# A second buffer for the left-over channels, earlier x loads, and y loads on another queue, in a bidirectional encoder layer

## The chip, the cores and the metric

The kernel runs on one core of one Trainium2 chip. TensorE (PE) multiplies matrices, VectorE (DVE), ScalarE (ACT) and GpSimd (POOL) do the elementwise work, and SyncE (SP) and ACT issue the DMAs. The metric is device time in microseconds (us), the median of several executions.

## The reference

One encoder layer is applied to two sequences, 1024 and 512 tokens of 1024 features, all in float32. Cut to what matters:

```python
proj = x @ w_in + b_in
u_lru, g_lru, q, k, v, gate_lru, gate_attn = jnp.split(proj, SPLIT_IDX, axis=-1)
u = depthwise_conv(u_lru, w_lru_conv, b_lru_conv, LRU_CONV_PAD)         # 4 taps, 1280 channels
h_fwd = rg_lru_scan(u, ...); h_bwd = flip(rg_lru_scan(flip(u), ...))    # gates by 8 blocks of 160 channels
y_lru = ((h_fwd + h_bwd) * gelu(g_lru)) @ w_lru_out
y_attn = windowed_gqa(q, k, v, rel_table, sink) @ w_attn_out            # window 128, relative bias
mix = (sigmoid(gate_lru) * y_lru + sigmoid(gate_attn) * y_attn) @ w_o + b_o
x = layer_norm(ALPHA * x + mix)
hu = depthwise_conv(x @ w_up + b_up, ...); val, gt = split(hu)
out = layer_norm(ALPHA * x + (gelu(gt) * val) @ w_down + b_down)
```

## The kernel before

The five engines run programs that are written out by hand and meet at semaphores. The long sequence (q = 0, T = 1024) goes first, then the short one (q = 1, T = 512). Each goes through the phases `lru`, `attn`, the products `y_lru`, `y_attn` and `w_o`, and `mlp`.

Every product is computed in float32 by three passes: each operand is split into a rounded head and a tail (XH and XL, W with two halves), and head by head, head by tail and tail by head are added (L794, L851, L944). A *slab* is a set of 128 output features of a weight matrix. For q = 0, SP loads each slab raw, POOL splits it (L678, L679), and SP saves the split slab to DRAM; there are two slots, so the split of a slab waits until PE has ended the one before last. For q = 1, SP fetches the saved slabs into four slots.

**Start.** ACT issues the DMAs of the constants and then of x (four of 1 MB, L1175). PE makes the rows of the relative bias by eight products of `rel_tab` and `onehot` (L821), ACT copies them out (L1195) and stores them, DVE makes the decay constants (L1565 to L1594), ACT makes the heads of x (L1180) and DVE its tails (L1584), and PE begins the first projection, 48 matmuls.

**lru.** The 1280 channels are eight blocks of 160: 128 channels of their own, and 32 left over. Four blocks' left-over channels make up a *rest tile*; there is one for each half (h = 0, 1), and they share the buffer `ur`. Block by block PE projects and multiplies by the gates (L851, and L854 for the left-over channels, which stand in `u_stack`). ACT takes the results out of PSUM (L1210, L1274), and exponentials, squares and roots follow (L1246 to L1260). DVE convolves (L1609), splits (L1618, L1619) and runs the two scans (L1639). At the half, the gates of block 4 need the second rest tile, convolved, split and moved to `u_stack` by three small DMAs.

**attn.** PE alternates scores (L927), slabs of the mixture gates (L944), transposes (L964) and products with the values (L977). ACT makes the exponentials (L1360), copies the transposed probabilities (PTH, L1378), and DVE makes their tails (PTL, L1755). When the last mixture slab is through, X is free, and ACT issues 16 DMAs that load y, the result of `lru`, into it (L1409); the last two of ten feature tiles (YR) are loaded after the phase's end (L1419).

**y products.** Eight slabs of `y_lru` (ten feature tiles each, 60 matmuls for q = 0, 30 for q = 1), then eight of `y_attn`. DVE multiplies each with its gate (L1779, L1786); ACT stores the product of `y_lru` to DRAM (L1441) and loads it back (L1451), and DVE adds it (L1788). The gates come from DRAM two at a time (L1422) and pass a sigmoid (L1434); a gate's load is issued when the product two before it has been taken.

## Time and profile before

| | |
|---|---|
| median of 3 runs | 2828.35 us (2826.54 to 2830.27) |
| the profiled execution's own time | 2825.69 us |
| its span, from the first to the last instruction | 2823.9 us |
| PE busy | 2689.8 us, 95% |
| DVE, ACT, POOL busy | 53%, 27%, 23% |
| mean granted TensorE clock | 0.981 |

The span lies 1.8 us under the execution's own time, and that is 2.7 us under the median. In the rows below, times are us from the span's start. A number in brackets behind an instruction is the time that its engine sat idle before it, with what ended it.

### The profile page before, as it was taken

How to read it: one execution, taken by the hardware profiler on the slowest of the kernel's cores; microseconds unless marked ns; L12 is line 12 of the kernel's file. 1: busy time of each engine (PE TensorE's matmuls, PEld its weight loads, DVE VectorE, ACT ScalarE, POOL GpSimd, SP SyncE). 2: the span in 40 equal slices, each digit the busy share in tenths (PEclk: the TensorE clock that was granted, in tenths of full speed). 3: DMA queues.
4: the chain of work that ended last, by engine and by line, in shares of the span. 5: the costliest groups of instructions: out<-in, count | busy, mean ns of one | idle time of the engine just before them, and what ended most of it. 6: DMA issues, size and time to landing. Idle time of an engine off the chain costs nothing.

```text
span 2823.9 us, 32102 instructions
## 1 busy us (share of the span) xinstructions
PE 2689.8 (95%) x11912; PEld 2209.5 (78%) x11912; DVE 1496.6 (53%) x1756; ACT 773.3 (27%) x1058; POOL 654.4 (23%) x332
## 2 busy tenths in 40 slices
PE   7997999999799999999999999988999899999998
PEld 5876778888588877888888888866778677788886
DVE  4799864434402647745446463567642304744445
ACT  3676623303210022010101011148831201311112
POOL 2553632232123522334343332400000000000000
PEclk9998999999899999999999999999999999999999
DMA  5555644444796743434343433456656694644454
GB/s 217 173 193 183 211 175 157 160 164 152 263 340 236 287 144 151 134 134 144 141 182 133 181 134 134 176 179 224 231 172 230 232 371 173 229 179 178 179 201 170
DMA packets 176568, 539.98 MB, mean 191 GB/s; under 512 B 14086, under 2 KB 40966, under 8 KB 174408
## 3 DMA queue, kind: packets, MB, share of 16 engines
q1 hardware_dynamic: 111552, 416.72, 41.2%
q10 hardware_dynamic: 64904, 121.75, 12.2%
q8 instruction: 74, 1.21, 0.2%
q14 instruction: 38, 0.31, 0.0%
HBM read 311.12 MB, written 216.27 MB: 187 GB/s over the span
## 4 chain that ended last, share of the span: by engine, by line
PE 79%; DVE 9%; DMA 6%; ACT 4%; ACTq 2%; issue 1%; DVEq 0%; SPq 0%
PE ps L794 46%; PE ps L1101 11%; PE ps L944 8%; PE ps L1022 4%; PE ps L851 3%; DMA gate_in<-gate_dram 2%; PE ps L977 2%; PE ps L927 2%; DMA W<-w_split 1%; PE ps L964 1%; PE ps L854 1%; ACTq L1409 1%; DMA yl_dram<-tau 1%; PE ps L1090 1%; DVE tau L1639 1%
## 5 line engine op out<-in xcount | busy, mean ns | idle before, releaser
L794 PE MATMUL ps<-XH,W 128*128 128x512 f32 x4224 | 1208.2, 392 | 22.0 <-DVE small L1929 8.6
L794 PEld LDWEIGHTS ps<-XH,W 128*128 128x128 f32 x4224 | 798.4, 189 | 198.4 <-issue 14.6
L794 PE MATMUL ps<-XL,W 128*128 128x512 f32 x2112 | 712.0, 391 | 0.0
L794 PEld LDWEIGHTS ps<-XL,W 128*128 128x128 f32 x2112 | 399.7, 189 | 83.2
L1101 PE MATMUL ps<-W,HH 128*128 128x512 f32 x1152 | 310.6, 389 | 1.6 <-DVE HL L1881 1.5
L1101 PEld LDWEIGHTS ps<-W,HH 128*128 128x128 f32 x1152 | 216.0, 188 | 47.5 <-DVE HL L1881 1.9
L678 POOL TENSOR_SCALAR W<-raw 128x1024 fp32r<-128x1024 f32 (+2 forms) x72 | 90.0, 1251 | 612.4 <-PE ps L794 291.0
L944 PE MATMUL ps<-XH,W 128*128 128x512 f32 x672 | 216.4, 393 | 0.0
L744 POOL TENSOR_SCALAR W<-raw 128x1024 fp32r<-128x1024 f32 x72 | 86.4, 1200 | 536.2 <-PE ps L794 223.5
L679 POOL TENSOR_TENSOR W<-raw,W 128x1024 fp32r<-128x1024 f32 (+2 forms) x72 | 207.3, 2879 | 6.0
L745 POOL TENSOR_TENSOR W<-raw,W 128x1024 fp32r<-128x1024 f32 x72 | 190.9, 2651 | 6.0
L1101 PE MATMUL ps<-W,HL 128*128 128x512 f32 x576 | 177.4, 389 | 0.0
L1893 DVE TENSOR_TENSOR acc<-ps,acc 128x1024 f32<-128x1024 f32 x60 | 73.5, 1225 | 162.9 <-PE ps L1101 159.0
L944 PEld LDWEIGHTS ps<-XH,W 128*128 128x128 f32 x672 | 126.2, 188 | 25.4
L944 PE MATMUL ps<-XL,W 128*128 128x512 f32 x336 | 131.1, 390 | 0.0
L1511 ACT ACTIVATE g_raw<-ps,cols 128x1024 f32<-128x1024 f32 (+1 forms) x48 | 43.4, 905 | 314.0 <-PE ps L794 310.0
L1868 DVE TENSOR_SCALAR v_conv<-v_raw,cols 128x1024 f32<-128x1024 f32 (+1 forms) x48 | 51.1, 1065 | 145.7 <-ACT v_raw L1511 144.4
L1101 PEld LDWEIGHTS ps<-W,HL 128*128 128x128 f32 x576 | 108.1, 188 | 22.5
L1868 DVE TENSOR_SCALAR g_conv<-g_raw,cols 128x1024 f32<-128x1024 f32 (+1 forms) x48 | 49.0, 1022 | 138.9 <-ACT g_raw L1511 137.5
L794 PE MATMUL ps<-ATH,W 128*128 128x512 f32 x384 | 110.0, 393 | 4.7 <-DVE gate_in L1786 4.0
L851 PE MATMUL ps<-u_head,W 128*128 128x512 f32 x240 | 85.8, 412 | 29.4 <-DMA u_stack<-ur_head 23.5
L1511 ACT ACT_TABLE_LOAD x12 | 15.4, 1283 | 343.8 <-PE ps L794 335.4
(189 smaller groups left out, 3396.2 us busy)
## 6 DMA issues: line engine op xcount, KB each, us to landing
w_split<-W SPq DMA_DIRECT2D x131, 1024.0 KB, 6.4
W<-w_split SPq DMA_DIRECT2D x130, 1024.0 KB, 6.8
raw<-w_mlp SPq DMA_DIRECT2D x72, 512.0 KB, 4.5
raw<-w_qkv_mix SPq DMA_DIRECT2D x28, 512.0 KB, 4.0
w_split<-W SPq DMA_DIRECT2D x8, 1280.0 KB, 11.5
W<-w_split SPq DMA_DIRECT2D x8, 1280.0 KB, 6.9
gate_dram<-mix_out ACTq DMA_DIRECT2D x16, 512.0 KB, 2.7
gate_in<-gate_dram ACTq DMA_DIRECT2D x16, 512.0 KB, 6.1
```

Of the source, the lines that this page charges most:

```text
L678: order(pool.tensor_scalar(half(0, slot, 0)[:, 0:width], raw[slot][:, 0:width], 1.0, 1.0, ALU.mult, ALU.mult))
L679: return pool.tensor_tensor(half(0, slot, 1)[:, 0:width], raw[slot][:, 0:width], half(0, slot, 0)[:, 0:width].bitcast(F32), ALU.subtract)
L744: order(pool.tensor_scalar(half(0, slot, 0)[:, 0:D_MODEL], raw[n % 2][:, 0:D_MODEL], 1.0, 1.0, ALU.mult, ALU.mult))
L745: pool.tensor_tensor(half(0, slot, 1)[:, 0:D_MODEL], raw[n % 2][:, 0:D_MODEL], half(0, slot, 0)[:, 0:D_MODEL].bitcast(F32), ALU.subtract). ...
L794: last = nc.tensor.matmul(bank(group, c), lhs(wl, k), rhs(xl, k, c), start=(k == 0 and n == 0), stop=(k == nk - 1 and n == 2))
L851: nc.tensor.matmul(ps[:, first + c, :], w[wl][:, m * P:(m + 1) * P], ut[xl][:, c * CH:(c + 1) * CH], start=(i == 0), stop=False)
L944: last = nc.tensor.matmul(ps[:, 2 + side, :], half(q, slot_of(q, "attn", slab), wl)[:, k * P:(k + 1) * P], x_rhs(xl, k, c), start=(k == 0 ...
L1022: last = nc.tensor.matmul(ps[:, 2 * pair + f, :], X[q][xl][:, k, tt * P:(tt + 1) * P], half(q, slot_of(q, "w_o", k), wl)[:, f * CH:(f + 1) ...
L1101: last = nc.tensor.matmul(ps[:, 2 * pair + f, :], (HH, HL)[xl][:, kk, tt * P:(tt + 1) * P], half(q, DOWN_SLOT[kk], wl)[:, f * CH:(f + 1) * ...
L1511: A1(dst[:, 1:T + 1], psum(k, T), ACT.Identity, bias=col("b_up", FT * k + FG * g + n)).then_inc(up_evac[q], 1)
L1868: order(V.tensor_scalar(dst[:, 0:T], src[:, 0:T], col("fconv_w", tile), col("fconv_b", tile), ALU.mult, ALU.add))
L1893: tell(V.tensor_tensor(acc[:, tt, :], ps[:, bank:bank + 2, :].rearrange("p a b -> p (a b)"), acc[:, tt, :], ALU.add), down_added[q], nt * ...
```

## The change

- **Start.** x is loaded ahead of the constants, with `cols` between its halves. The heads and tails of x come first on ACT and DVE. The rows of the relative bias are made by one product with 8 output rows, behind the second projection, stored to DRAM, and repeated 128 times by a DMA from DRAM to DRAM in block 1. DVE makes the decay constants behind the split of block 0.
- **Half.** `ur` has two buffers. ACT takes the second rest tile between the exponentials and the squares of the first; DVE convolves and splits it inside the recurrence of block 3. SP, no longer ACT, issues the three DMAs into `u_stack`, behind the load of the slab `("g", 1, 0)`.
- **y loads.** SP issues them, for q = 0 behind the second load of a `y_lru` slab, for q = 1 ahead of the fetch of the fourth; for q = 1 the YR loads too.
- **y products.** The first two slabs of `y_lru` are interleaved: eight tiles of each, then the last two tiles of each.
- **z.** For q = 1 the products of `y_lru` stay in eight buffers `z_kept` and do not pass DRAM.

```diff
-        ur = place("ur", [P, TMAX])
+        ur = [place("ur0", [P, TMAX])]
...
+        ur.append(place("ur1", [P, TMAX]))
...
+                    if (kind, h, jj) == ("g", 1, 0):
+                        stack_rests(sp, 0, T, 1, 0)
...
+                def load_y(q, T):
+
+                    sp.wait_ge(y_stored[q], 32 * (RT + 1))
+                    sp.wait_ge(slab_done, first_slab(q, "y_lru") + 2)
+                    for i in range(BLOCKS // 2):
+                        for dst, src in zip(X[q], (yh_dram, yl_dram)):
+                            for k in (2 * i, 2 * i + 1):
+                                sp.dma_start(dst[:, k, 0:T].bitcast(F32), src[q][k, :, :]).then_inc(y_in[i][q], 16)
+                    if q:
+                        for dst, src in zip(YR[q], (yh_dram, yl_dram)):
+                            sp.dma_start(dst[:, :, 0:T].bitcast(F32), src[q][BLOCKS:RT, :, :].rearrange("k p t -> p k t")).then_inc(y_in[4][q], 16)
+
-                two_at_a_time("y_lru", A["w_lru"], SLAB, D_MODEL)
+                two_at_a_time("y_lru", A["w_lru"], SLAB, D_MODEL, lambda: load_y(0, T))
...
-                        for hd in range(HEADS):
-                            nc.tensor.matmul(ps[:, hd, :], rel_tab[:, hd * P:(hd + 1) * P], onehot[:, :],
-                                             start=True, stop=True).then_inc(rel_mm, 1)
...
+                        if q == 0 and e == order_lru[1]:
+                            pe.wait_ge(consts_in, 48)
+                            nc.tensor.matmul(ps[0:HEADS, 7, :], rel_tab[:, :], onehot[:, :], start=True, stop=True).then_inc(rel_mm, 1)
...
+                    for m in range(2):
+                        slab_in(q, "y_lru", m)
+                        y_product(m, range(BLOCKS))
+                    for m in range(2):
+                        y_product(m, range(BLOCKS, RT)).then_inc(slab_done, 1)
+                    for m in range(2, KD):
                         pe.wait_ge(prod_taken[q], m + 1)
...
+                load_x(0, 0, 2)
+                act.dma_start(cols[:, :], A["cols"]).then_inc(cols_in, 16)
+                load_x(0, 2)
...
+                    def make_constants():
+                        act.wait_ge(rel_mm, 1)
+                        A1(rel_row[:, :], ps[0:HEADS, 7, :], ACT.Copy).then_inc(rel_evac, 1)
...
+                        act.wait_ge(consts_ready, 1)
+                        A1(lam_t[1], lam_t[0], ACT.Exp, scale=-1.0).then_inc(exp_lam, 1)
...
-                        if jj == REST_TILE:
-                            if h:
-                                act.wait_ge(input_gated[q], 5)
-                        elif k >= 2:
+                        if jj < REST_TILE and k >= 2:
...
                     take("u", 0, 0)
                     stack_rests(act, q, T, 0, 0)
+                    if q == 0:
+                        make_constants()
                     take("u", 0, 1)
+                    if q == 0:
+                        act.wait_ge(rel_saved, 16)
+                        act.wait_ge(consts_ready, 2)
...
-                        decays(h, REST_TILE, [r[:, 0:T] for r in sigr[0:2]])
-                        if h == 0:
-                            take("u", 1, REST_TILE)
+                        decays(h, REST_TILE, [r[:, 0:T] for r in sigr[0:2]],
+                               (lambda: take("u", 1, REST_TILE)) if h == 0 else (lambda: None))
                         roots(h, REST_TILE)
                         store_y(act, q, T, h, HALF - 1)
                         if h == 0:
                             take("u", 1, 1)
-                            stack_rests(act, q, T, 1, 0)
...
-                            if kv == KV - 1 and fills(n) and not fills(n + 1):
-
-                                for i in range(BLOCKS // 2):
-                                    for dst, src in zip(X[q], (yh_dram, yl_dram)):
-                                        for k in (2 * i, 2 * i + 1):
-                                            act.dma_start(dst[:, k, 0:T].bitcast(F32), src[q][k, :, :]).then_inc(y_in[i][q], 16)
...
+                    def begin_second_half():
+                        convolve(1, REST_TILE)
+                        split_channels(1, REST_TILE)
+
...
+                        gated = z_kept[m] if q else z_out[q][m % 2]
+                        tell(V.tensor_tensor(gated[:, 0:T], psum(m % 2, T), gate_in[q][m % 2][:, 0:T], ALU.mult),
                              prod_taken[q], m + 3)
```

ACT at the half of the long sequence, before, from the second exponential of the first rest tile (sigr) to the channels of block 5 (u_70):

```order
L1249 ACTIVATE sigr_90<-sigr_90,small 128x1024
L1254 ACTIVATE sq<-sigr_89 128x1024
L1254 ACTIVATE sig_rest<-sigr_90 128x1024
L1210 ACTIVATE u_raw<-ps,cols 128x1024
L1227 ACTIVATE ur<-u_raw,cols 128x1024
L1260 ACT_TABLE_LOAD
L1260 ACTIVATE tau_78<-tau_78 128x1024
L1260 ACTIVATE tau_79<-tau_79 128x1024
L535 DMA yh_dram<-tau_81 128x1024
L536 DMA yl_dram<-tau_80 128x1024
L1210 ACTIVATE u_raw<-ps,cols 128x1024
L1227 ACTIVATE u_70<-u_raw,cols 128x1024
```

The same stretch of ACT now, where ur_93 is the second buffer:

```order
L1289 ACTIVATE sigr_90<-sigr_90,small 128x1024
L1253 ACTIVATE u_raw<-ps,cols 128x1024
L1267 ACTIVATE ur_93<-u_raw,cols 128x1024
L1295 ACTIVATE sq<-sigr_89 128x1024
L1295 ACTIVATE sig_rest<-sigr_90 128x1024
L1301 ACT_TABLE_LOAD
L1301 ACTIVATE tau_78<-tau_78 128x1024
L1301 ACTIVATE tau_79<-tau_79 128x1024
L543 DMA yh_dram<-tau_81 128x1024
L544 DMA yl_dram<-tau_80 128x1024
L1253 ACTIVATE u_raw<-ps,cols 128x1024
L1267 ACTIVATE u_70<-u_raw,cols 128x1024
```

The two instructions that take the second rest tile moved ahead of the squares; the roots (tau_78, tau_79) still stand ahead of block 5's channels and of the sigmoids that follow them.

DVE at the half, before, from the sum of block 3's two scans to the split of the second rest tile:

```order
L1640 TENSOR_TENSOR tau_80<-tau_80,tau_81 128x1024
L1643 TENSOR_TENSOR tau_80<-tau_80,gelu_g 128x1024
L1646 CAST tau_81<-tau_80 128x1024
L1647 TENSOR_TENSOR tau_80<-tau_80,tau_81 128x1024
L1624 TENSOR_TENSOR sigr_91<-sigr_91,ur 128x1024
L1625 TENSOR_TENSOR sigr_92<-sigr_92,ur 128x1024
L1629 SCALAR_TENSOR_TENSOR tau_78<-sq,tau_78 128x1024
L1629 SCALAR_TENSOR_TENSOR tau_79<-sig_rest,tau_79 128x1024
L1609 SCALAR_TENSOR_TENSOR ur<-u_raw,cols,ur 128x1024 x3
L1618 CAST ur_head<-ur 128x1024
L1619 TENSOR_TENSOR ur_tail<-ur,ur_head 128x1024
```

The same stretch of DVE now:

```order
L1682 TENSOR_TENSOR tau_80<-tau_80,tau_81 128x1024
L1651 SCALAR_TENSOR_TENSOR ur_93<-u_raw,cols,ur_93 128x1024 x3
L1660 CAST ur_head<-ur_93 128x1024
L1661 TENSOR_TENSOR ur_tail<-ur_93,ur_head 128x1024
L1686 TENSOR_TENSOR tau_80<-tau_80,gelu_g 128x1024
L1689 CAST tau_81<-tau_80 128x1024
L1690 TENSOR_TENSOR tau_80<-tau_80,tau_81 128x1024
L1666 TENSOR_TENSOR sigr_91<-sigr_91,ur_85 128x1024
L1667 TENSOR_TENSOR sigr_92<-sigr_92,ur_85 128x1024
L1671 SCALAR_TENSOR_TENSOR tau_78<-sq,tau_78 128x1024
L1671 SCALAR_TENSOR_TENSOR tau_79<-sig_rest,tau_79 128x1024
```

The convolution and the split moved ahead of seven instructions; the last two of these are what ACT's roots wait for.

PE at the first `y_lru` slabs of the long sequence, before, from the last tile out of X to the begin of the second slab (W_54 and W_55 are the two slots):

```order
L794 MATMUL ps<-XH,W_54 128x512 x2
L794 MATMUL ps<-YRH,W_54 128x512 x2
L794 MATMUL ps<-YRL,W_54 128x512 x2
L794 MATMUL ps<-YRH,W_54 128x512 x4
L794 MATMUL ps<-YRL,W_54 128x512 x2
L794 MATMUL ps<-YRH,W_54 128x512 x2
L794 MATMUL ps<-XH,W_55 128x512 x2
```

PE now, from the end of the second slab's X tiles to the begin of the third slab:

```order
L821 MATMUL ps<-XH,W_55 128x512 x2
L821 MATMUL ps<-YRH,W_54 128x512 x2
L821 MATMUL ps<-YRL,W_54 128x512 x2
L821 MATMUL ps<-YRH,W_54 128x512 x4
L821 MATMUL ps<-YRL,W_54 128x512 x2
L821 MATMUL ps<-YRH,W_54 128x512 x2
L821 MATMUL ps<-YRH,W_55 128x512 x2
L821 MATMUL ps<-YRL,W_55 128x512 x2
L821 MATMUL ps<-YRH,W_55 128x512 x4
L821 MATMUL ps<-YRL,W_55 128x512 x2
L821 MATMUL ps<-YRH,W_55 128x512 x2
L821 MATMUL ps<-XH,W_54 128x512 x2
```

The first slab's end moved behind the X tiles of the second; between the end of the first slab and the begin of the third, which comes into the first's slot, there are 12 matmuls now, where there were 60.

## Rows read from the trace of the kernel before

**Rows 1.** The page: the span of the profiled execution.

```profile
span 2823.9 us, 32102 instructions
```

**Rows 2.** Waits of PE over the whole span: us in total, times, longest us.

```profile
PE ps L851 <- DMA u_stack<-ur_head: 23.5, 3, 15.6
PE ps L977 <- DVE PTL L1755: 21.0, 3, 11.2
...
PE ps L794 <- DVE XL L1584: 6.9, 1, 6.9
...
PE ps L794 <- DMA YRL<-yl_dram: 4.1, 2, 3.9
PE ps L794 <- DVE gate_in L1786: 4.0, 1, 4.0
```

**Rows 3.** Timeline of the start: start us, us, engine, line, operation.

```profile
2.95 1.97 ACTq L1175 DMA_DIRECT2D x_in<-xT  x4
...
7.34 14.02 PE L821 MATMUL ps<-onehot,rel_tab 33*128 33x512 f32 x16 [7.34 <-DMA rel_tab<-rel_tab]
...
41.14 1.12 ACT L1210 ACTIVATE u_raw<-ps,cols 128x1024 f32<-128x1024 f32 x1 [10.90 <-PE ps L794]
```

**Rows 4.** The tile x_in in 0 to 110 us: ns min/median/max, starts; landing.

```profile
L1180 ACT ACTIVATE XH<-x_in x8: 1039/1040/1040, 22.6 to 29.2; 128x1024 fp32r<-128x1024 f32 x8
L1584 DVE TENSOR_TENSOR XL<-x_in,XH x8: 1224/1226/1226, 26.9 to 35.7; 128x1024 fp32r<-128x1024 f32 x8
...
DMA to landing us min/median/max: 7.4/11.6/18.1
```

**Rows 5.** The chain that ended last: start us, us, what.

```profile
785.73 185.25 PE ps L794 x816
...
2266.16 8.85 DMA gate_in<-gate_dram
```

**Rows 6.** Timeline of the long sequence's half: ACT, DVE and PE.

```profile
201.89 2.20 ACT L1249 ACTIVATE sigr<-sigr,small 128x1024 f32<-128x1024 f32 x2
...
233.30 1.12 ACT L1274 ACTIVATE sig<-ps,cols 128x1024 f32<-128x1024 f32 x1 [4.37 <-PE ps L854]
...
204.27 1.56 DVE L1640 TENSOR_TENSOR tau<-tau,tau 128x1024 f32<-128x1024 f32 x1
...
219.79 3.93 DVE L1609 SCALAR_TENSOR_TENSOR ur<-u_raw,cols,ur 128x1024 f32<-128x1024 f32 x3
...
229.56 1.19 PE L851 MATMUL ps<-u_head,W 128*128 128x512 f32 x2 [15.62 <-DMA u_stack<-ur_head]
```

**Rows 7.** Stretches: us, busy us of each engine, granted clock, DMA share, GB/s.

```profile
229.60:233.00 3.40, 3.40 (x8) 2.75 (x9) 3.33 (x3) 0.00 (x0) 0.00 (x0) 0.50 0.00 0
745.50:773.20 27.70, 11.84 (x37) 8.62 (x36) 6.93 (x19) 5.85 (x16) 0.00 (x0) 0.56 0.97 376
```

**Rows 8.** Timeline of the short sequence's half: ACT, DVE and PE.

```profile
1964.92 1.34 ACT L1249 ACTIVATE sigr<-sigr,small 128x512 f32<-128x512 f32 x2
...
1969.48 2.33 DVE L1609 SCALAR_TENSOR_TENSOR ur<-u_raw,cols,ur 128x512 f32<-128x512 f32 x3
...
1976.50 0.76 PE L851 MATMUL ps<-u_head,W 128*128 128x512 f32 x1 [6.71 <-DMA u_stack<-ur_head]
```

**Rows 9.** Timeline of the end of the long sequence's attention: ACT and DVE.

```profile
741.25 1.63 ACTq L1409 DMA_DIRECT2D XH<-yh_dram  x2
...
755.87 0.51 ACT L1360 ACTIVATE probs<-probs,small 128x256 f32<-128x256 f32 x1 [15.84 <-issue]
...
746.72 0.17 DVE L1731 TENSOR_SCALAR small<-small 128x4 f32<-128x4 f32 x1
```

**Rows 10.** Timeline of POOL: the split of the third `y_lru` slab.

```profile
789.03 1.26 POOL L678 TENSOR_SCALAR W<-raw 128x1280 fp32r<-128x1280 f32 x1 [47.20 <-PE ps L794]
790.38 2.95 POOL L679 TENSOR_TENSOR W<-raw,W 128x1280 fp32r<-128x1280 f32 x1
```

**Rows 11.** Timeline of the end of the short sequence's attention: ACT and PE.

```profile
2248.07 1.08 ACT L1378 ACTIVATE PTH<-ps 128x512 fp32r<-128x512 f32 x2 [11.57 <-issue]
...
2239.30 1.23 PE L964 MATMUL ps<-ident,probs 128*128 128x128 f32 x8 [3.43 <-DVE probs L1742]
```

More of the change, by code:

```diff
@@ L233, in build @@
         gate_in.append([place(f"gate_in{i}1", [P, SEQS[1]]) for i in range(2)])
-        z_out.append([place(f"z_out{i}1", [P, SEQS[1]]) for i in range(2)])
-        z_in.append([place(f"z_in{i}1", [P, SEQS[1]]) for i in range(2)])
+        z_kept = [place(f"z_kept{m}", [P, SEQS[1]]) for m in range(4)]
         wo = [[], [place(f"wo{k}1", [P, 2, D_MODEL], F32R) for k in range(6)]]
+        part(at_gs)
+        z_kept += [place(f"z_kept{m}", [P, SEQS[1]]) for m in (4, 5)]
+        part(at_x + 40 * 1024)
+        z_kept += [place(f"z_kept{m}", [P, SEQS[1]]) for m in (6, 7)]
         part(turn)
@@ L582, in _, with two_at_a_time @@
                         moves_of_block(0, T, h, jj - 1)
+                    if (kind, h, jj) == ("g", 1, 0):
+                        stack_rests(sp, 0, T, 1, 0)
                 blk = BLOCKS - 1
-                def two_at_a_time(phase, array, width, width_ahead):
+                def two_at_a_time(phase, array, width, width_ahead, between=lambda: None):
                     s0 = first_slab(0, phase)
@@ L643, in _ @@
                         free = first_slab(1, phase) + n - 4 + 3
+                        if (phase, n) == ("y_lru", 3):
+                            load_y(1, T)
                         fetch(free, FIRST[phase] + n, slot_of(1, phase, n), width)
@@ L783, in bank, with product @@
                     return ps[:, 2 * group + c, :]
-                def product(group, T, nk, lhs, rhs, ready=None):
+                def product(group, T, nk, lhs, rhs, ready=None, part=None):
                     last = None
-                    for k in range(nk):
+                    for k in part or range(nk):
                         if ready:
@@ L842, in gates @@
                         pe.wait_ge(stack_moved[q], 48 * (blk + 1))
+                        if q == 0 and blk == 0:
+                            pe.wait_ge(rel_evac, 1)
                         for m in range(5):
@@ L996, in _, with y_rhs, y_ready_of, y_product @@
                     pe.wait_ge(mix_taken[q], KD * 2)
+                    pe.wait_ge(prod_taken[q], 2)
                     s0 = first_slab(q, "y_lru")
-                    for m in range(KD):
+                    def y_rhs(t, kk, c):
+                        if kk < BLOCKS:
+                            return x_rhs(t, kk, c)
+                        return YR[q][t][:, kk - BLOCKS, c * CH:(c + 1) * CH]
+                    def y_ready_of(kk):
+                        if kk % 2 == 0:
+                            pe.wait_ge(y_in[kk // 2][q], 64 if kk < BLOCKS else 32)
+                    def y_product(m, part):
+                        return product(m % 2, T, RT, slab_lhs(slot_of(q, "y_lru", m)), y_rhs, y_ready_of, part)
+                    for m in range(2):
[4 more added lines that the diff above has]
+                    for m in range(2, KD):
                         pe.wait_ge(prod_taken[q], m + 1)
-                        project(m % 2, T, "y_lru", m, RT,
-                                lambda t, kk, c: (x_rhs(t, kk, c) if kk < BLOCKS else
-                                                  YR[q][t][:, kk - BLOCKS, c * CH:(c + 1) * CH]),
-                                lambda kk: kk % 2 == 0 and pe.wait_ge(y_in[kk // 2][q], 64 if kk < BLOCKS else 32))
+                        slab_in(q, "y_lru", m)
+                        y_product(m, range(RT)).then_inc(slab_done, 1)
                     pe.wait_ge(at_in[q], 32 * (KD // 2))
@@ L1171, in gate_psum, with load_x @@
                     return ps[:, first:first + T // CH, :].rearrange("p a b -> p (a b)")
-                def load_x(q):
-                    for i in range(KD // 2):
+                def load_x(q, first=0, end=KD // 2):
+                    for i in range(first, end):
                         act.dma_start(x_in[q][:, 2 * i:2 * i + 2, 0:SEQS[q]],
@@ L1289, in _ @@
                             roots(h, jj)
+                            if q == 0 and blk == 1:
+                                repeat_rows()
                             if jj < HALF - 1:
@@ L1579, in log_sigmoid_of_lambda @@
                     order(V.tensor_scalar(decay_p, t0, 8.0, None, ALU.mult))
-                    order(V.tensor_scalar(decay_n, t0, -8.0, None, ALU.mult))
+                    order(V.tensor_scalar(q_bias, cols[:, COLS["b_qkv"]:COLS["b_qkv"] + HEADS], SCALE, None, ALU.mult))
+                    tell(V.tensor_scalar(decay_n, t0, -8.0, None, ALU.mult), consts_ready, 2)
                 def tail_of_x(q, k):
@@ L1630, in decay_steps, with recur @@
                                  q_ready[q], 2 * n + d + 1)
-                    def recur(h, jj, r, i, gate):
+                    def recur(h, jj, r, i, gate, between=lambda: None):
                         n = 5 * h + jj
@@ L2026 @@
         "ident": np.eye(P, dtype=np.float32), "onehot": bucket_onehot(),
-        "rel_tab": np.repeat(np.concatenate([a["rel_table"], np.ones((1, HEADS), np.float32)]), P, axis=1),
+        "rel_tab": np.concatenate([a["rel_table"], np.ones((1, HEADS), np.float32)]),
         "b_o": a["b_o"][0], "ln1_g": a["ln1_g"][0], "ln1_b": a["ln1_b"][0], "b_down": a["b_down"][0],
```

82 lines of the change are left out of this document (44 added, 38 removed).

## The prediction

> **What bounds the kernel now.** I read the page first: a span of 2823.9 us [rows 1], of which TensorE (PE) is busy for 95%. An edit therefore pays only where it takes idle time from PE, or where it lets PE start its first product sooner. So the next view was PE's waits, grouped by what ended them [rows 2]. The reader is to see that a few places hold most of the idle time: the tile `u_stack` at the half (23.5 us in three waits, the longest 15.6), the probabilities' tails PTL (21.0 us in three, the longest 11.2), the last tail of x (6.9), and in the short sequence's y products one wait of 3.9 for YRL and one of 4.0 for the sum with z (L1786). Then I read the timeline at each of these places. The change touches all of them. The sum below is made against the profiled execution (2825.69 us) and is then taken from the median, 2828.35; the two are 2.7 us apart, which is within the 0.2% (5.7 us) that a measurement of this kernel can tell from no change.
>
> **Start: 13 us gained (11 to 15).** Before, x is issued from 2.95 us on, behind four constants; an issue takes 1.97/4 = 0.49 us [rows 3], so three of them fewer (`cols` goes between the halves and delays the last two loads by one issue) bring x forward by 1.5 to 2.0. The last x load lands at 2.95 + 3 x 0.49 + 18.1 = 22.5 [rows 3, 4], now at about 20.5. DVE's and ACT's work on x does not begin with it: the heads begin at 22.6 and the tails at 26.9 [rows 4], because ACT first copies the eight bias products, and PE's first evacuation comes at 41.14 after 10.90 of waiting [rows 3]. With the heads first they keep up with the loads, and behind the last load stand two heads (2 x 1.04), one tail (1.23) and the last six matmuls, at 0.227 us each from the chain's 816 matmuls in 185.25 us [rows 5], or double at half clock: 20.5 + 2.1 + 1.2 + 1.4 to 2.7 = 25 to 27.5. That is about 15 ahead of 41.14. One bias product comes back behind the second projection, 14.02/8 = 1.75 us [rows 3]; a slower clock at the start of a stretch may take something too. The decay constants and the copy of the bias rows hide behind PE's third projection (48 x 0.227 = 10.9 us); without that cover they would cost at most some 2 us ahead of the first gates.
>
> **Half of the long sequence: 2 us (0 to 4), where the wait is 15.6.** ACT's second exponential ends at 201.89 + 2.20 = 204.1, and now takes the rest tile at once, about 2.2 us by two instructions of 1.1; the convolution can start at 206.5 instead of 219.79, right behind the sum of the scans, which ends at 204.27 + 1.56 = 205.8 [rows 6]. So the product that waited until 229.56 could start some 13 earlier. But the seven DVE instructions that stood between 205.83 and 219.79, 13.96 us in all, do not vanish: they now come behind the convolution and split. ACT's roots wait for the last two of them, and in ACT's queue the roots stand ahead of block 5's channels and of the sigmoids. Where DVE's order is only turned round, the last of the ten (seven plus convolution plus split) ends at the same time as before, and ACT's first sigmoid of block 4 comes at 230 to 233 instead of 233.30 [rows 6]. PE runs ahead by two of the five gate outputs (two pairs of banks) and waits there. The stall moves from `u_stack` into the gates of block 4, and most of it stays. The product after such a stall runs at a granted clock of 0.50, for 3.40 us [rows 7], which costs 1.7; two stalls instead of one may cost it twice. I take 2.
>
> **Half of the short sequence: 1.7 (0 to 3).** The same places: the exponentials end at 1964.92 + 1.34 = 1966.26, with the take 1.5 later, so the convolution starts at 1967.8 against 1969.48 [rows 8]. Here the five outputs take one bank each, so ACT is not needed as early. Of PE's 6.71 us of idle, 1.7 go.
>
> **y loads in the long sequence: 9 (7 to 9).** ACT issues 16 DMAs from 741.25 on, and its next exponentials start at 755.87, after 15.84 us put down to issue; what they wait for was ready at 746.72 + 0.17 = 746.89 [rows 9]. In 745.50 to 773.20 PE is busy for 11.84 of 27.70 us [rows 7], and that is the PTL wait. With the issues on SP the exponentials can start 8.98 earlier. What is late next is y itself: 16 loads of 512 KB at the 376 GB/s of that stretch, with a DMA share of 0.97 [rows 7], are 22.3 us, so they land by 763.6 at the latest. PE begins `y_lru` at 789.03 - 60 x 0.227 = 775.4 [rows 5, 10], 9 earlier at 766.4, and takes the tiles in pairs. So y is just in time. On SP the loads stand behind the second `y_lru` slab and ahead of the third, whose raw form is needed at 780.
>
> **y loads in the short sequence: 8 (7 to 8).** PE's transposes of the last block end at 2239.30 + 1.23 = 2240.53, their copy PTH starts at 2248.07, after 11.57 us put down to issue [rows 11]. The transposes come in eight, and the copy could begin with their last, near 2240.3. This wait is 7.8.
>
> The Trainium skill speaks against both terms (*DMA: Bandwidth & Descriptors*, section *Issuing engines are not separate DMA queues*): all queues share the 16 engines, and a second issuer saves only the sequencer's time, "which is usually small relative to the DMA itself". By that rule alone the sum would be 17 us less. The rows put the issue at 15.84 us on the path against 22.3 us of transfer, which is not small; the rule's case stands as a rival below.
>
> **y products of the short sequence: 6.7 (2 to 10).** The YRL wait (3.9) falls, since SP issues these loads before the phase's end. The z wait (4.0) falls because z does not leave the chip [rows 2], and so does some of the time when ACT's queue stood behind z stores. What is late next is the gates: a load takes 8.85 us, the product of a slab 30 x 0.227 = 6.8 [rows 5], loads are issued when the product two before has been taken, and they share ACT's queue with the loads of the attention's output. With two in flight that is near to binding, and I take 1.2 off 7.9.
>
> **Interleaving, third slab: 3 lost (1.6 to 4.5).** The third slab goes into the first's slot, and POOL begins its split when PE is through with the first: 789.03, for 1.26 + 2.95, to 793.33 [rows 10]. Before, 60 matmuls (13.6 us) covered these 4.3 us. Now only 12 stand between, 2.7 us. PE waits 1.6, and a restart at 0.50 as above costs up to 1.7 more. What the interleaving itself would hide, a wait for YR, is in the short sequence's term; in the long sequence I find no wait there to hide. For the short sequence four slots are filled by fetches, and no such wait arises. The repeat of the bias rows (2 MB) lies in block 1, far from their use; the cost is nothing as long as no transfer is waited for there.
>
> **Sum.** 13 + 2 + 1.7 + 9 + 8 + 6.7 - 3 = 37.4 us; 2828.35 - 37.4 gives 2791, and from the profiled execution 2788.3.
>
> **Rivals.**
> - *The gates bind in the short sequence.* With z and YRL gone, PE outruns the loads of 8.85 us, by 8.85 - 6.8 = 2 us a slab over some three slabs. For it: the chain's row has such a load on the path already [rows 5]. Against it: two are in flight. The term falls to about 1: 2797.
> - *The half's stall goes whole.* If DVE's moved instructions are faster without POOL beside them, or ACT's roots come early enough, 10 to 12 of the 15.6 go rather than 2: 2781. Against it: the order of ACT's queue.
> - *Moved issue gains nothing.* If the transfers bind, at a share of 0.97 [rows 7], PE waits for y instead of PTL; 17 us stay: 2808. Against it: the arithmetic of 763.6 against 766.4, and in the short sequence half the bytes.
> - *SP's queue makes it slower.* The 16 y loads stand ahead of the raw third slab. If their wait or issue holds SP until its split is late, PE waits at the third slab and each slab behind it. It is needed at 780; it decides when it comes 37 us later, at 817, and at 825, say, the time is 2836. Against it: 16 issues took ACT 15.84 us [rows 9], which leaves SP ahead of 760.
>
> **Chances.** Forecast 0.64, and its own range, with the terms' ends taken together where they are likely to coincide, 2783 to 2799 (all low ends would give 2806, all high ones 2781). Gates bind 0.13, half whole 0.11, issue gains nothing 0.07, SP slower 0.03, no change that can be told 0.02. A range of 2778 to 2806 takes in the first three and leaves out the last three. Faster 0.95, same 0.02, slower 0.03.
>
> **What would show it.** In the changed profile: the first evacuation of `u_raw` at 25 to 28 us; no DMA of ACT into XH; PTL waits near 5 us in sum; the `u_stack` wait at the long half at 3 to 5 us, and a new wait of PE on ACT inside the gates of block 4 of 7 us or more; a new wait of PE on POOL at the third `y_lru` slab of some 2 us; no wait on YRL or on the sum with z in the short sequence. I am wrong if the gates of block 4 have no such wait, if PE waits for XH at `y_lru`, or if the first evacuation stays above 32.

## The result and the profile after

| | before | after |
|---|---|---|
| median, same job | 2827.44 us (4 runs) | 2803.53 us (2802.23 to 2804.45, 4 runs) |
| ratio | 1 | 0.9914, 95% interval 0.9902 to 0.9926 |
| span of the profiled execution | 2823.9 us | 2801.4 us |

The change makes the kernel 23.9 us faster. The forecast was 2791 us, 37 us faster, with a range of 2778 to 2806: the sign and the range hold, but a third of the forecast gain is missing. The range that the prediction gave to its forecast alone, 2783 to 2799, does not hold the measured time; only the wider one does, which also takes in rivals, and by 2.5 us. A second measurement of the changed kernel in another job gave 2801.78 us, ratio 0.9902 [0.9885, 0.9918]. So medians of the same kernel differ by some 2 us between jobs, and below, a difference of less than 4 us is read from the traces rather than from the times. One execution of the experiment with the sigmoids ahead of the roots took 7911 us, far from all others, and is in none of the numbers below.

The waits of PE after, over the whole span (us in total, times, longest us), which answer to [rows 2]:

```profile
PE ps L871 <- ACT sig L1320: 15.6, 6, 6.5
PE ps L987 <- DVE probs L1789: 12.9, 2, 9.5
PE ps L821 <- DVE XL L1628: 11.9, 3, 11.3
...
PE ps L821 <- DVE z_kept L1827: 7.4, 1, 7.4
...
PE ps L871 <- DMA u_stack<-ur_head: 5.3, 1, 5.3
PE ps L871 <- POOL W L706: 4.8, 1, 4.8
...
PE ps L1000 <- DVE PTL L1802: 4.2, 3, 2.2
...
PE ps L821 <- DVE z_out L1827: 1.9, 1, 1.9
PE ps L871 <- DVE u_tail L1661: 1.9, 1, 1.9
...
PE ps L821 <- DMA XL<-yl_dram: 1.3, 1, 1.3
```

Two lines of the same view before:

```profile
PE ps L964 <- DVE probs L1742: 6.9, 2, 3.4
...
PE ps L851 <- ACT sig L1274: 5.8, 5, 1.3
```

Most of the waits named in [rows 2] did go: PTL from 21.0 to 4.2 us, YRL and the sum with z to nothing, `u_stack` from 23.5 to 10.1 (5.3, and 4.8 that this view puts down to POOL: that split is of a 128x1024 slab, and the gates' slab is 128x640. SP issued the last of the three `u_stack` DMAs at 207.62; they landed after 2.3 to 2.5 us, and PE started at 210.15). The one for x's tails grew from 6.9 to 11.9, because PE no longer makes the eight bias products while x comes; it ends at 11.32, where the first product of x started at 28.29 before. Four lines are new or have grown where a stall has moved to: ACT's sigmoids (5.8 before, 15.6 now), the probabilities `probs` (6.9 before, 12.9 now), `z_kept` (7.4) and `z_out` (0.7 before, 1.9 now). Two small ones are new as well: `u_tail` (1.9), at the first gates of the short sequence, where PE waited 1.2 for `u_stack` before, and XL (1.3), at the short sequence's y products.

How far PE is ahead, read from the start of the same matmul in both timelines, shows where the gain arose:

| place of PE | before | after | ahead by |
|---|---|---|---|
| third gate output of block 0 | 67.77 | 57.46 | 10.3 |
| third gate output of block 1 | 142.75 | 134.19 | 8.6 |
| block 5, third gate output (behind the half) | 267.45 | 258.35 | 9.1 |
| last scores of the long attention | 744.40 | 736.17 | 8.2 |
| transposes behind w_o, long | 1054.32 | 1042.63 | 11.7 |
| first gates of the short sequence | 1891.69 | 1878.85 | 12.8 |
| half of the short sequence | 1976.50 | 1962.03 | 14.5 |
| last transposes of the short attention | 2239.30 | 2224.39 | 14.9 |
| transposes behind w_o, short | 2402.56 | 2379.91 | 22.7 |

**Start.** Timeline after, ACT, DVE and PE, and behind it one stretch (us, busy us of PE, PEld, DVE, ACT, POOL, granted clock, DMA share, GB/s):

```profile
26.30 1.12 ACT L1253 ACTIVATE u_raw<-ps,cols 128x1024 f32<-128x1024 f32 x1 [3.56 <-PE ps L821]
...
55.00 1.28 ACT L1320 ACT_TABLE_LOAD   x1 [3.35 <-DVE small L1624]
...
47.14 0.18 DVE L1608 TENSOR_SCALAR small<-cols 128x20 f32<-128x20 f32 x1
...
54.75 0.18 DVE L1624 TENSOR_SCALAR small<-small 128x20 f32<-128x20 f32 x1
...
57.46 1.22 PE L871 MATMUL ps<-u_head,W 128*128 128x512 f32 x2 [4.58 <-ACT sig L1320]
```

```profile
57.40:61.80 4.40, 4.34 (x10) 3.47 (x11) 1.45 (x2) 1.53 (x3) 0.00 (x0) 0.50 0.27 112
```

The first evacuation comes at 26.30, where it was at 41.14 [rows 3]: 14.8 us. From there to the first gate product PE takes 1.2 us longer than before, as the bias product now stands in between (48.99, where it was 62.63). Then DVE begins the decay constants at 47.14 only and ends them at 54.9, and ACT waits for them ahead of its first sigmoid, so PE waits 4.58 us, where it waited 1.25 before. It then restarts at a granted clock of 0.50, which takes another 1.7: 8.6 us are left.

**Half of the long sequence.** Timeline after, ACT, DVE, POOL and PE, which answers to [rows 6]:

```profile
215.72 1.06 ACT L1301 ACTIVATE tau<-tau 128x1024 f32<-128x1024 f32 x1 [14.75 <-DVE tau L1671]
...
197.90 6.04 DVE L1651 SCALAR_TENSOR_TENSOR ur<-u_raw,cols,ur 128x1024 f32<-128x1024 f32 x3 [0.65 <-ACT ur L1267]
...
200.45 2.40 POOL L716 TENSOR_TENSOR gs<-gs_raw,gs 32x640 fp32r<-32x640 f32 x1
...
210.15 1.19 PE L871 MATMUL ps<-u_head,W 128*128 128x512 f32 x2 [4.84 <-POOL W L706]
...
222.99 1.22 PE L871 MATMUL ps<-u_head,W 128*128 128x512 f32 x2 [6.49 <-ACT sig L1320]
```

The idle time of 15.62 us has become two of 4.84 and 6.49, each with a half-clock restart behind it; the lead grows by 0.5 us only.

**End of the long attention.** Timeline after and, first, a row of the chain that ended last:

```profile
732.15 18.84 DMA al_dram<-AOL
```

```profile
739.03 0.51 ACT L1407 ACTIVATE probs<-probs,small 128x256 f32<-128x256 f32 x1 [7.25 <-DVE small L1778]
...
751.08 0.60 ACT L1433 ACTIVATE AOH<-ps 128x512 fp32r<-128x512 f32 x1 [8.44 <-DMA al_dram<-AOL]
...
754.48 1.97 PE L987 MATMUL ps<-ident,probs 128*128 128x128 f32 x8 [9.52 <-DVE probs L1789]
...
790.37 0.70 PE L821 MATMUL ps<-XH,W 128*128 128x512 f32 x2 [1.92 <-DVE z_out L1827]
```

ACT's exponentials no longer stand behind DMA issues; they start when DVE is through. But the store of one block's attention output, issued at 732.15 with SP's y loads already under way, takes 18.84 us to land. Before, the same store was issued at 740.30, just ahead of ACT's y loads, and landed after 4.1 us. ACT and DVE own two buffers for that output and wait for this store before they take the next but one block; behind that wait stand DVE's probabilities and PE's last transposes.

The view puts PE's wait of 1.92 us at the third `y_lru` slab down to DVE's product of the second slab. But in the kernel the third slab needs the product of the first, which ended at 787.05, and its own split on POOL:

```profile
787.37 2.90 POOL L706 TENSOR_TENSOR W<-raw,W 128x1280 fp32r<-128x1280 f32 x1
```

This ends at 790.27, and PE starts at 790.37. So it is the wait on POOL that was forecast.

**End of the short attention.** The chain after, start us, us, what; it answers to [rows 5, 11]:

```profile
2223.06 12.80 DMA al_dram<-AOL
...
2237.75 7.92 DMA al_dram<-AOL
...
2245.89 6.88 DMA gate_in<-gate_dram
...
2252.80 0.64 ACT gate_in L1475
...
2253.56 0.70 DVE z_kept L1827
```

The same thing, one step longer: the store that lands late (12.80 us) holds ACT until 2235.9, so the last store is issued at 2237.75 and lands at 2245.67. Only then does the phase end, and only then are the first gates loaded. PE has done two slabs by then and waits 7.4 us for `z_kept`.

### The profile page after: what moved, and what is told of

It reads as the page before. It is cut to its first block, busy times and chain, and to the rows that moved or that the text cites. A ratio compares the mean times of both kernels' runs of the same rounds, so it can differ in the third digit from the quotient of the medians.

```text
span 2801.4 us, 32048 instructions
## 1 busy us (share of the span) xinstructions
PE 2680.2 (96%) x11898; PEld 2206.3 (79%) x11898; DVE 1499.3 (54%) x1756; ACT 769.4 (27%) x1051; POOL 659.3 (24%) x332
## 4 chain that ended last, share of the span: by engine, by line
PE 80%; DVE 9%; DMA 4%; ACT 4%; issue 1%; ACTq 1%; SPq 0%; DVEq 0%
PE ps L821 48%; PE ps L1140 11%; PE ps L967 8%; PE ps L1061 4%; PE ps L871 3%; PE ps L950 2%; PE ps L1000 1%; DMA al_dram<-AOL 1%; PE ps L987 1%; PE ps L874 1%; PE ps L1129 1%; DMA yl_dram<-tau 1%; DMA x_in<-xT 1%; DMA W<-w_split 1%; DVE raw L1989 1%
## 5 line engine op out<-in xcount | busy, mean ns | idle before, releaser
L821 PE MATMUL ps<-XH,W 128*128 128x512 f32 x4224 | 1210.9, 393 | 36.9 <-DVE XL L1628 11.9
L1140 PEld LDWEIGHTS ps<-W,HL 128*128 128x128 f32 x576 | 108.1, 188 | 22.5
L871 PE MATMUL ps<-u_head,W 128*128 128x512 f32 x240 | 89.4, 428 | 27.6 <-ACT sig L1320 15.6
```

Source lines behind the costliest of these rows:

```text
L821: last = nc.tensor.matmul(bank(group, c), lhs(wl, k), rhs(xl, k, c), start=(k == 0 and n == 0), stop=(k == nk - 1 and n == 2))
L871: nc.tensor.matmul(ps[:, first + c, :], w[wl][:, m * P:(m + 1) * P], ut[xl][:, c * CH:(c + 1) * CH], start=(i == 0), stop=False)
L1140: last = nc.tensor.matmul(ps[:, 2 * pair + f, :], (HH, HL)[xl][:, kk, tt * P:(tt + 1) * P], half(q, DOWN_SLOT[kk], wl)[:, f * CH:(f + 1) * ...
```

## The experiments

Theories: **A**, the missing 14 us went into new waits, above all the attention's stores behind the y loads and ACT's wait for the decay constants. **B**, the terms of the prediction hold, and something else takes time. Every kernel below is the changed one with one edit; medians are those of its job, ratios are to the kernel before of the same job.

**The wait for the decay constants, moved.**

```diff
                     if q == 0:
                         act.wait_ge(rel_saved, 16)
-                        act.wait_ge(consts_ready, 2)
...
                             act.wait_ge(gate_evac[q], 5 * blk + 2 + gate_banks(T))
+                            if q == 0 and blk == 0:
+                                act.wait_ge(consts_ready, 2)
                             decays(h, jj, [side(r, jj, T) for r in sig[0:2]])
```

> ACT waits for the decay constants only ahead of its first decay, no longer ahead of the first sigmoid of block 0; all else as in the changed kernel (2803.5 us). Theory A: PE's wait of 4.58 us inside the gates of block 0 is this wait, because DVE makes the constants behind the split of block 0. The wait falls to about 1.2 us and the half-clock restart behind it goes: 2798 us (2797 to 2801). Rival B: DVE binds the first blocks anyway, so the wait comes back one block later, on the tails of u or on a sigmoid of block 1: 2802.5 to 2804.5 us.

Measured 2799.12 us, ratio 0.9886 [0.9871, 0.9902]. PE's timeline at this place:

```profile
54.14 0.74 PE L871 MATMUL ps<-u_head,W 128*128 128x512 f32 x2 [1.25 <-ACT sig L1319]
```

The wait is 1.25 us, as before the change, and two matmuls take 0.74 us here, where they took 1.22 at half clock. From there on PE is 5.0 us further ahead (block 1's wait begins at 128.02, not 133.04). Theory A holds.

**A third buffer for the attention's output.**

```diff
-        AOH = [place(f"AOH{i}", [P, CH], F32R) for i in range(2)]
+        AOH = [place(f"AOH{i}", [P, CH], F32R) for i in range(3)]
...
+        AOL.append(place("AOL2", [P, CH], F32R, at=at_gs))
...
-                            if blk >= 2:
-                                act.wait_ge(ao_stored[blk % 2][q], 32 * (blk // 2))
+                            if blk >= 3:
+                                act.wait_ge(ao_stored[blk % 3][q], 32 * (blk // 3))
```

> A third buffer for the attention's output (AOH, AOL), so that ACT and DVE no longer wait for the store of two blocks ago; y loads stay on SP. Theory A: in the changed kernel that store is queued behind the y loads on the shared DMA engines (18.9 us from issue to landing), ACT and DVE wait for it, and PE's 9.5 us ahead of the last transposes come from there. With a third buffer that wait falls to about 3.4 us as it was at this place before; in the short sequence the last stores are issued some 7 us earlier, so the gates are loaded some 5 us earlier and the wait of 7.4 us on z_kept falls to 2 to 4: 2793 us (2790 to 2797). Rival B: the transfer of y itself binds, PE waits for XH or XL in the first y_lru slabs instead: 2800 to 2804 us.

Measured 2794.96 us, ratio 0.9886 [0.9869, 0.9904]; four of the five executions lie between 2794.76 and 2795.67, one at 2804.87. The waits of PE in 730 to 800 us, the same in 2200 to 2380 us, and the stretch from the last block's products on:

```profile
PE ps L988 <- DVE probs L1791: 3.4, 1, 3.4
```

```profile
PE ps L822 <- DVE z_kept L1829: 4.5, 1, 4.5
```

```profile
743.50:760.20 16.70, 12.10 (x31) 8.68 (x32) 5.81 (x12) 2.44 (x5) 0.00 (x0) 0.52 1.04 414
```

The wait for `probs` falls from 9.5 to 3.4 us and the one for `z_kept` from 7.4 to 4.5, and in the y products PE waits for XH or XL no longer than 1.3. The long wait for `probs` differs from one execution to the next, 6.8 to 10.1 us in the eight traces with two buffers and the loads on SP, but it is 3.4 in all four traces with three buffers. So the store is the cause, and the transfer of y is not: rival B falls, and so does the prediction's rival "moved issue gains nothing", which had PE waiting for y. The long sequence gains 3.5 us, not the 6.1 that the wait lost: PE's granted clock is 0.52 in that stretch, from the products of the last block but one on, and these ran at 1.00 in the changed kernel's trace (742.6 to 745.0).

**The y loads back on ACT.** The edit restores the loop behind `store(n - 1)` and the two YR loads on ACT, and takes `load_y` off SP.

> Only the y loads go back to ACT's queue (all of them, YR too, at their old places); start, half, interleaving and z as in the changed kernel. Theory A: moving them took the issue off ACT but put the attention's stores behind 8 MB (4 MB) of loads, so most of the 9 and 8 us went into the new waits; undone, the time is 2806 to 2812 us. Rival B, by the terms of the prediction: 17 us come back, 2819 to 2822 us. Rival C: nothing was gained at all, 2802 to 2805 us.

Measured 2814.47 us, ratio 0.9947 [0.9934, 0.9961]. PE's waits over the whole span:

```profile
PE ps L998 <- DVE PTL L1806: 21.1, 3, 12.0
...
PE ps L819 <- DVE z_kept L1831: 5.0, 2, 2.9
```

Between the theories: some 11 us come back (10.9 or 12.7, by which measurement of the changed kernel it is compared with), not 3 to 9 and not 17. By the places of PE it is 6.2 us in the long sequence and 5.3 in the short one. So moving the loads is worth some 11 us, where the prediction had 17. The longest wait for `probs` is 3.4 in this trace too, as with a third buffer.

**The long sequence's first two slabs one after the other.** For q = 0 the loop `for m in range(KD)` does all ten tiles of each slab again.

> The long sequence's first two y_lru slabs one after the other again, no interleaving there; the short sequence keeps it. Rival B, by the prediction: no YR wait to hide in the long sequence, and the wait of 1.9 us at the third slab goes: 2800 to 2802 us. Theory A: with the y phase begun at 760.5 us and YR landing at 780.9 us, the first slab would reach YR at 771.4 and wait 7 to 9 us; the interleaving hides that: 2808 to 2812 us.

Measured 2811.40 us, ratio 0.9932 [0.9919, 0.9946]. PE's waits in 730 to 800 us:

```profile
PE ps L821 <- DMA YRL<-yl_dram: 8.1, 1, 8.1
```

Theory A holds. The interleaving hides a wait of 8.1 us for YR in the long sequence, and the prediction had said that there was none. Before the change the two waits for YRL were 4.1 us in sum and 3.9 the longest [rows 2], so 0.2 in the long sequence; now the y phase begins earlier, and YR, loaded after the attention's end, would be late.

**Sigmoids ahead of the roots at the half.** ACT's order there:

```diff
+                        if h == 0 and q == 0:
+                            take("u", 1, 1)
+                            gate_of(1, 0, 0)
+                            gate_of(1, 0, 1)
                         roots(h, REST_TILE)
                         store_y(act, q, T, h, HALF - 1)
-                        if h == 0:
+                        if h == 0 and q:
                             take("u", 1, 1)
```

> At the half of the long sequence ACT takes block 5's channels and the first two sigmoids of block 4 ahead of the roots of the first rest tile, not behind them; all else as in the changed kernel (2803.5 us). Theory A: PE's second stall at the half (6.5 us on ACT's sigmoid) comes from the order of ACT's queue, where the roots wait 14.75 us for DVE. It goes, and the half-clock stretch with it: 2796 to 2799 us. Rival B: DVE is busy without a gap from 196 to 242 us and carries the half; roots that come some 4 us later only delay DVE's scans, and the wait comes back at a later block on a sigmoid or on the tails of u: 2802 to 2806 us.

Measured 2808.43 us, the median of five executions (2803.55 to 2812.46), ratio 0.9935 [0.9921, 0.9948]. PE's timeline at the half and at the next block:

```profile
222.84 1.22 PE L871 MATMUL ps<-u_head,W 128*128 128x512 f32 x2 [3.23 <-ACT sig L1309]
260.79 1.22 PE L871 MATMUL ps<-u_head,W 128*128 128x512 f32 x2 [7.85 <-ACT sig L1309]
```

The stall of 6.49 falls to 3.23, and one of 7.85 comes a block later, where 1.15 stood. Rival B holds on the mechanism, and the time is even worse than it said. The roots come 2.6 us later (218.36, not 215.72), DVE idles 3.0 us for them, and ahead of block 5's first sigmoid ACT then waits 4.18 us for a scan of DVE: DVE has no slack at the half, and what delays it comes back. At the last scores of the long attention PE is 5.8 us behind the changed kernel (741.92, not 736.17). The trace is of the fastest of the five executions; there the wait for `z_kept`, at a place that this edit does not touch, is 2.5 us. It is 7.1 to 7.6 in the six other traces that share the buffers, the loads on SP and the late gates; why it was short here is open.

**The short sequence's first gates loaded during the attention.** `gate_in` trades places with two `z_kept` buffers:

```diff
+                            if q and kv == KV - 1 and n == 1:
+                                load_gate(0)
+                                load_gate(1)
...
-                    load_gate(0)
-                    load_gate(1)
+                    if q == 0:
+                        load_gate(0)
+                        load_gate(1)
```

> In the short sequence the first two gates are loaded during the attention, into a place of their own (gate_in trades places with two z_kept buffers); their sigmoids still come behind the phase's end. Theory A: PE's wait of 7.4 us on z_kept is the load of the first gates, issued only when the attention's last store has landed (2245.7 us), and the sigmoid could come 5.5 us earlier without it: the wait falls to 1 to 2.5 us, 2797 to 2800 us. Rival B: the gates' loads bind anyway, so the wait comes back at the third to fifth slab of y_lru: 2802 to 2804 us.

Measured 2800.42 us, ratio 0.9900 [0.9885, 0.9914]. PE's waits in 2215 to 2380 us:

```profile
PE ps L820 <- DVE z_kept L1830: 1.8, 1, 1.8
```

The median is 0.4 us above theory A's range. The wait falls from 7.4 to 1.8 us, as it says, and no later one takes its place: from the last transposes to those behind w_o PE needs 147.7 us (2229.11 to 2376.82), where the changed kernel needs 155.5. The one trace with a short wait, that of the run before, needs 149.2 without this edit, so the wait is not lost in every execution. The time shows only 1 to 3 of these 7.8 us; in this execution PE had lost 4.7 us by 2225, at places that the edit does not touch (one is told at the end).

**z back through DRAM in the short sequence.** `z_out`, `z_dram` and `z_in` as before the change, for both sequences.

> Only the short sequence's z goes back through DRAM (stored and loaded by ACT, two buffers each). Prediction's term: the wait of 4.0 us on the sum with z comes back, and with the stores in ACT's queue some of the gates' lateness: 2807 to 2810 us. Rival: the gates' loads set the pace of these slabs either way, and the z loads hide behind them: 2802 to 2805 us.

Measured 2811.07 us, ratio 0.9936 [0.9922, 0.9950]. PE's waits in 2215 to 2400 us:

```profile
PE ps L823 <- DVE z_kept L1829: 7.5, 2, 7.1
PE ps L823 <- DVE gate_in L1836: 5.5, 1, 5.5
```

The sum with z waits 5.5 us again, and from the last transposes to those behind w_o PE needs 162.9 us, 7.4 more than in the changed kernel. By the medians keeping z is worth 7.5 to 9.3 us. The time lies 1 us above the expected range; the prediction's 4.0 was too little, and the rival falls.

**The half's order undone.**

> Only the half goes back: ACT takes the second rest tile behind the squares, DVE convolves it behind the decay steps of the first rest tile, ACT issues the three DMAs into u_stack (the second buffer stays, unused by the order). By the changed kernel's trace the early second tile gave 0.5 us in the long sequence and 1.5 in the short one, because the stall moved from u_stack to the sigmoids: 2804 to 2807 us. Rival, that the half gave most of its 15.6 us and something else lost them: 2812 to 2818 us.

Measured 2807.31 us, ratio 0.9922 [0.9908, 0.9936]. PE's waits over the whole span:

```profile
PE ps L867 <- DMA u_stack<-ur_head: 23.9, 2, 15.6
```

The old stall of 15.6 us is back, and the time is 3.8 to 5.5 us longer, just above the expected range and far from the rival's 12. The early second tile removes 11 us of waiting at `u_stack` in the long sequence and returns most of it.

**The repairs together.** Constants, third buffer and early gates; the second kernel has the sigmoids ahead of the roots as well.

> Three repairs together: the wait for the decay constants ahead of the first decay, the third buffer for the attention's output, and the first gates of the short sequence loaded early. Theory A: they cure separate waits, 5.0 + 3.5 (the long sequence's part of the third buffer) + 7 us: 2787 to 2790 us. Rival B: they overlap, or the y transfer binds next in the short sequence: 2791 to 2796 us.

> The same three repairs and the sigmoids ahead of the roots at the half. Theory A on the half: another 4 to 6 us below the kernel with three repairs, 2782 to 2786 us. Rival B: no gain from the fourth, 2787 to 2791 us.

Measured 2792.87 us, ratio 0.9877 [0.9862, 0.9891], and 2797.89 us, 0.9893 [0.9878, 0.9907]. The first is the fastest kernel of the study, 34 us ahead of the one before. The fourth repair costs 5 us, as its own run said, and its time lies outside both expectations. The three do not add up. PE's waits with three repairs, in 730 to 800 us and in 2215 to 2380 us:

```profile
PE ps L821 <- DMA YRL<-yl_dram: 3.0, 1, 3.0
```

```profile
PE ps L821 <- DVE z_kept L1833: 5.1, 3, 2.9
...
PE ps L821 <- DMA XL<-yl_dram: 1.9, 2, 1.7
```

In the long sequence the y products begin 17.9 us behind the last scores, where the third buffer alone had 20.1, and PE now waits 3.0 us for YRL in spite of the interleaving. In the short one there are three waits on `z_kept`, at later slabs: PE now outruns the gates' loads, which is the prediction's rival "the gates bind". Rival B of this run holds.

**The attention's output loaded two slabs later, on top of the three repairs.**

```diff
-                        if m < KD // 2:
-                            load_attention(m)
+                        first = 2 if q else 0
+                        if first <= m < first + KD // 2:
+                            load_attention(m - first)
```

> The three repairs together (2792.9 us), and in the short sequence the loads of the attention's output two slabs later. Theory A: in the kernel with three repairs the gates bind the short sequence's y_lru (three waits on z_kept, 5.1 us), because their loads of 6 to 12 us share the DMA engines with the loads of the attention's output; later loads free them: 2788 to 2791 us. Rival B: the fetches of the slabs delay the gates, not these loads: 2791.5 to 2794.5 us.

Measured 2798.97 us, ratio 0.9893 [0.9877, 0.9910]. PE's waits in 2215 to 2400 us:

```profile
PE ps L821 <- DMA ATL<-al_dram: 10.1, 1, 10.1
...
PE ps L821 <- DVE z_kept L1834: 1.2, 1, 1.2
```

The waits for the gates go from 5.1 to 1.2 us, so these loads did delay them, as theory A said of the cause. But the first `y_attn` slab waits 10.1 us for the last of the moved loads. Neither expected time was met.

## Why the prediction was right, and where it failed

The forecast had most of the places right and their sizes too large. Every term, or pair of terms, came out below its forecast, two even below their low ends (the start, 8.6 against 11, and the short sequence's attention and y products, 7.7 against the 9 of 7 and 2). The stated range holds the time because it reaches to the sum of all low ends, so it is right on the sign and the mechanism of most terms, and on the size by its width.

Most of the signs that the prediction named did come: the evacuation at 26.30, PTL waits of 4.2 us in sum, `u_stack` at 4.84, the wait for the third slab, no wait for YRL or the sum with z. The new wait on ACT at block 4 is 6.49, a little under the 7 that it named. One sign of being wrong came in a small form: in the short sequence's first `y_lru` slabs PE waits 1.3 us for XL, the tails of y.

Three figures of its working do not come out of its own rows. The start's sum ends at 25.2 to 26.5, not 27.5. Of the 15.9 us that PE is idle in 745.50 to 773.20, 12.0 are the PTL wait; 3.4 are a wait for `probs`, which stayed. And from ACT's first y load at 741.25 to its exponentials at 755.87 there are 14.6 us, not 15.84.

- **Start, forecast 13, got 8.6.** The evacuation at 26.30 lies within 25 to 28, and the bias product cost 1.2 of the 1.75 that it was given. The step that failed: "the decay constants and the copy of the bias rows hide behind PE's third projection". The work could have; its place in DVE's order, behind two convolutions and splits, put its end 6 us past PE's. The bound of "some 2 us" was too small as well: the wait took 3.3 us more than the old one and the half-clock restart the rest, 5.0 in all, shown by moving the wait.
- **Halves, forecast 2 and 1.7, got 0.5 and 1.6.** The mechanism was right, to the place: a shorter `u_stack` wait (4.84, forecast 3 to 5) and a new one on ACT inside the gates of block 4 (6.49, forecast 7). With the sigmoids first most of it moved on to block 5, so the order of ACT's queue alone does not make it: DVE's full run of instructions stands behind it.
- **y loads, forecast 9 and 8, worth 11 together.** The step looked at what the issue held up, and at when y lands, but not at what else uses the DMA engines. The Trainium skill's rule (*DMA: Bandwidth & Descriptors*, *Issuing engines are not separate DMA queues*) that all issuers share 16 engines and interleave agrees with the trace in that respect: a store on ACT's queue, issued among SP's loads, landed after 18.84 us, where it had taken 4.1. Its other half, that only a usually small issue time is saved, does not fit here: undone, the move costs some 11 us. The forecast weighed the rule only for the loads' own landing; it should have been asked of every transfer issued beside them.
- **Interleaving, forecast 3 lost.** The third slab's wait was right, in its cause and its size (1.92, forecast 1.6). Wrong was that nothing is hidden in the long sequence: the edit hides 8.1 us that the earlier edits would have laid open. So the 9 us of the y loads rested on the interleaving, and the two terms could not be priced apart. Long attention and y phase together: forecast 6, got 3.5.
- **y products of the short sequence, forecast 6.7 with 1.2 for the gates.** The waits for YRL and z fell as said, and keeping z was worth more than 4.0. The gates were named as what is late next, but with loads that share a queue; the cause was that their issue waits for the attention's last store, and the price 7.4. With the attention's term: forecast 14.7, got 7.7 to 7.8.
- **Slower by SP's queue:** nothing of it; SP issues the third slab's load at 740.14, and PE's wait at that slab is 1.92 us.

By the places of PE, 8.6 + 0.5 + 3.5 + 1.6 + 7.7 = 21.9; the other 0.6 of the 22.5 by which the spans differ is small gains and losses at places that the change is not aimed at (-0.9 up to the long attention's last scores, 1.1 up to the short sequence's first gates, 0.4 up to its last transposes).

Left open: whether SP could issue the y loads behind the last stores at no loss, and whether DVE could make the constants between the tails of x. Neither was tried.

## What to carry to other kernels

Moving DMA issues to an idle queue frees the busy engine, but what that engine stores next can land much later, beside the moved transfers; here it was 18.84 us in place of 4.1. Look for the buffers that wait for those stores, and give them one more. Where two waits overlap in time, removing the visible one uncovers the other, so edits at one place are to be priced as one. And where the engine behind a stall has a full schedule, reordering the engine that waits for it may only shift the stall; here most of it came back a block later.

## What the runs showed of the hardware

The same wait of PE, some 1.92 us at the third `y_lru` slab, was followed by full clock in the changed kernel and by a stretch at 0.57 in the kernel with early gates. The stretch behind that wait, first the one, then the other:

```profile
790.40:794.40 4.00, 4.00 (x18) 3.29 (x19) 0.00 (x0) 1.06 (x1) 3.75 (x2) 1.00 1.01 374
```

```profile
791.70:795.70 4.00, 4.00 (x11) 3.14 (x12) 0.00 (x0) 1.06 (x1) 3.74 (x2) 0.57 0.99 395
```

In both PE is busy for all of the 4 us, with 18 matmuls at a granted clock of 1.00 and 11 at 0.57. The next 250 us of products then took 250.07 us in the one and 251.67 in the other (790.37 to 1040.44, 791.67 to 1043.34). Of the twelve traces with this wait, three show it (0.57, 0.67 and 0.68 in the 4 us behind it). It is one source of the scatter of some 2 us between executions, and a reason to read small effects from the place and not from the sum.

DVE's convolution of the rest tile, three instructions, took 6.04 us here with POOL's split beside it, and 3.93 us in [rows 6], where POOL had no work. The Trainium skill (*SBUF — State Buffer*, *SBUF: two separate sides*) says that a DVE instruction with two SBUF inputs and a GpSimd instruction that reads SBUF exclude each other from a shared port pair. These two times agree with that; no run here measured it by itself.
